# Product weights in their own order in scratch DRAM, one transfer a chunk, with the copies issued by ScalarE

## What was changed

The raw blocks and the sums now lie in one scratch tensor, `scr_q`, in the order in which the products use them, so a chunk of two products is one transfer of 4 KB a partition instead of two of 2 KB a partition. The raw blocks reach it through 33 transfers within DRAM (step `gr`), spread over the gate steps of tiles 2 and 3. The sums go there in four transfers of 128 KB a step (before: two of 256 KB). Both kinds are issued by ScalarE, where SyncE issued the stores of the sums before. The first product load waits for all of them.

```diff
+    if mt in (G_TILES[0] - 2, G_TILES[0] - 1):
+        for i in range(3 * NB):
+            slot = 4 * i // 3 - (NJ if mt == G_TILES[0] - 1 else 0)
+            if 0 <= slot < NJ:
+                fill[slot].append(("gr", mt, i))
...
+    scr_q = nc.dram_tensor("scr_q", [(len(PRODUCTS) + 1) // 2, 128, 2048], BF16, kind="Internal").ap()
-    scr_g = nc.dram_tensor("scr_g", [4, NB, 128, 2, 512], BF16, kind="Internal").ap()
...
+        def unit_d(p, n):
+
+            x = PRODUCTS.index((p, n))
+            return scr_q[x // 2][:, 1024 * (x % 2):1024 * (x % 2) + 1024]
+
+        def column_d(p, j):
+
+            return unit_d(p, j // 2)[:, 512 * (j % 2):512 * (j % 2) + 512]
...
             if kind == "q":
-                pieces = []
-                for u, (p, n) in enumerate(G_ORDER[2 * a:2 * a + 2]):
-                    at = ring[:, s, 1024 * u:1024 * u + 1024].rearrange("p (j c) -> p j c", j=2)
-                    if p < 4:
-                        c = 512 * (p - 1 + (p == 3))
-                        pieces.append((at, None, scr_gu[2 * n:2 * n + 2, :, c:c + 512].rearrange("j p c -> p j c")))
-                    else:
-                        pieces.append((at, None, scr_g[G_PLACE[p], n]))
-                return pieces
+                n = 1024 * len(PRODUCTS[2 * a:2 * a + 2])
+                return [(ring[:, s, 0:n], scr_q[a][:, 0:n])]
...
     # ScalarE
+                elif kind == "gs":
+                    a.wait_ge(dve["gm"], i + 1)
+                    for f, p in enumerate(G_PLACE):
+                        a.dma_start(out=column_d(p, i), in_=quarter(g_room[i % 5], f)).then_inc(g_out[i % 5], 16)
+                elif kind == "gr":
+                    n, f = divmod(i, 3)
+                    for j in (2 * n, 2 * n + 1):
+                        place, value = kept_at["g", j, 0]
+                        a.wait_ge(ring_kept[place], value)
+                    block = (0, 1, 3)[f]
+                    a.dma_start(out=unit_d(f + 1, n).rearrange("p (j c) -> p j c", j=2),
+                                in_=scr_gu[2 * n:2 * n + 2, :, 512 * block:512 * block + 512].rearrange("j p c -> p j c")
+                                ).then_inc(raw_out, 16)
...
     # SyncE
                     if (m, chunk[0]) == (G_TILES[0], "q"):
+                        s.wait_ge(raw_out, 16 * 3 * NB)
                         for r in range(5):
                             g_stored(s, r)
...
-                elif kind == "gs":
-                    s.wait_ge(dve["gm"], i + 1)
-                    for h in range(2):
-                        s.dma_start(out=scr_g[2 * h:2 * h + 2, i // 2, :, i % 2, :].rearrange("f p c -> p f c"),
-                                    in_=two(g_room[i % 5][:, h, :])).then_inc(g_out[i % 5], 16)
```

More of the change, by code:

```diff
@@ L40 @@
 G_PLACE = {5: 0, 7: 1, 6: 2, 4: 3}
+O_PLACE = {5: 0, 7: 1, 6: 2, 4: 3, 1: 4, 2: 5, 3: 6}
 T_PLACE = {5: 0, 4: 1, 7: 2, 6: 3}
@@ L51, in product_order @@
     return seq
-G_ORDER = product_order()
-G_AT = {pn: x for x, pn in enumerate(G_ORDER)}
-NX = len(G_ORDER)
+PRODUCTS = product_order()
+G_AT = {pn: x for x, pn in enumerate(PRODUCTS)}
+NX = len(PRODUCTS)
 W_EARLY = ((6, NB - 2), (6, NB - 1), (3, NB - 1))
@@ L239, in batches @@
         behind = {1: ["c1"], 5: ["ee"], 2: ["s0"], 6: ["c2"], 7: ["u1"], 3: ["u0", "a0"], 4: ["sg", "a1"]}
-        for x, (p, n) in enumerate(G_ORDER):
+        for x, (p, n) in enumerate(PRODUCTS):
             if x % 2 == 0:
@@ L364, in psum_plan @@
             phase = "batch"
-            p, n = G_ORDER[i]
+            p, n = PRODUCTS[i]
             if p in (1, 5):
@@ L504, in build_nc @@
         t_out = [es.enter_context(nc.semaphore(f"t_out{s}")) for s in range(4)]
+        raw_out = es.enter_context(nc.semaphore("raw_out"))
         g_out = [es.enter_context(nc.semaphore(f"g_out{s}")) for s in range(5)]
@@ L563, in rows_d, with down_d @@
             return t[(mt * 4 + b) * 128:(mt * 4 + b + 1) * 128, :]
+        def unit_d(p, n):
[3 more added lines that the diff above has]
+            return unit_d(p, j // 2)[:, 512 * (j % 2):512 * (j % 2) + 512]
+        def down_d(mt, chunk):
+            kind, a, g = chunk
+            half, kg = (a, g) if kind == "d" else ((0, g), (0, 3 + g), (1, 3 + g))[a - 1]
+            return half, kg, DN_K0[kg], DN_GROUPS[kg]
@@ L565, in chunk_d, with given_d @@
+        def given_d(k):
+            s = k % RING
+            mt, chunk = LOADS[k]
+            if chunk[0] == "g":
+                return ring[:, s, :], wgu_d[chunk[1]]
+            half, _, k0, nk = down_d(mt, chunk)
+            return ring[:, s, 0:512 * nk], wdn_d[half, :, k0:k0 + nk, :].rearrange("p k c -> p (k c)")
         def chunk_d(k):
             s = k % RING
-            mt, (kind, a, g) = LOADS[k]
+            mt, chunk = LOADS[k]
+            kind, a, g = chunk
             if kind == "g":
-                return [(ring[:, s, :], wgu_d[a], scr_gu[a])]
+                return [(ring[:, s, :], scr_gu[a])]
@@ L587, in chunk_d @@
-            return [(ring[:, s, 0:512 * nk], wdn_d[half, :, k0:k0 + nk, :].rearrange("p k c -> p (k c)"),
-                     scr_dn[half, kg, :, 0:nk, :].rearrange("p k c -> p (k c)"))]
+                return [(ring[:, s, 0:512 * nk], scr_t[T_PLACE[a], g, :, 0:nk, :].rearrange("p k c -> p (k c)"))]
+            half, kg, _, nk = down_d(mt, chunk)
+            return [(ring[:, s, 0:512 * nk], scr_dn[half, kg, :, 0:nk, :].rearrange("p k c -> p (k c)"))]
         def nw(mt):
@@ L596, in dw_value, with nb, gp_value, projected @@
             return 2 * (len(W_ORDER) * nw(mt) + W_ORDER.index((i, g))) + q + 1
[L598 to L603, removed]
+        def nb(mt, i):
+            return NB * (mt - G_TILES[0]) + i
+        def gp_value(mt, p, i):
+            return len(PRODUCTS) * (mt - G_TILES[0]) + PRODUCTS.index((p, i)) + 1
         def gated(mt):
             if mt in G_TILES:
-                return pe["gp"], NX * (mt - G_TILES[0]) + NX
+                return pe["gp"], gp_value(mt, *PRODUCTS[-1])
             return pe["gu"], NJ * (mt + 1)
+        def projected(mt):
+            return pe["o"], 4 * (mt + 1)
         def a_done(mt, k, half):
             if mt in G_TILES:
-                return pool["a1"] if half else dve["a0"], nb(mt, k // 2) + 1
+                return pool["a1"] if half else dve["a0"], NB * (mt - G_TILES[0]) + k // 2 + 1
             return dve["a"], NJ * mt + k + 1
@@ L631, in emptied @@
                 return (dve["a"] if n else act["sil"]), nth(*step)
[L632 to L635, removed]
+            if kind in ("G0", "E", "U0", "G1"):
+                return {"G0": act["s0"], "E": act["ee"], "U0": dve["a0"], "G1": act["sg"]}[kind], nb(mt, i) + 1
             if kind == "de":
@@ L653, in build_nc @@
             key = (is_cast(k), k % RING)
-            total[key] = total.get(key, 0) + 16 * len(chunk_d(k))
+            total[key] = total.get(key, 0) + 16 * (1 if is_cast(k) else len(chunk_d(k)))
             landed.append(total[key])
@@ L672, in used_up @@
             if kind == "q":
-                return pe["gp"], gp_value(mt, *G_ORDER[min(2 * a + 1, NX - 1)])
+                return pe["gp"], gp_value(mt, *PRODUCTS[min(2 * a + 1, len(PRODUCTS) - 1)])
             if kind == "w":
@@ L684, in build_nc @@
                 s = LOAD[mt, chunk] % RING
-                count[s] = count.get(s, 0) + 16
+                count[s] = count.get(s, 0) + 16 * len(chunk_d(LOAD[mt, chunk]))
                 kept_at[chunk] = kept_k[LOAD[mt, chunk]] = (s, count[s])
@@ L701, in g_stored, with g_count @@
         def g_stored(e, r):
-            e.wait_ge(g_out[r], 32 * len(range(r, NJ, 5)))
+            e.wait_ge(g_out[r], g_count(r, NJ))
+        def g_count(r, n):
+            return 64 * len(range(r, n, 5))
         def tensor_program(t):
@@ L854, in tensor_program @@
                         t.wait_ge(dve["hs"], nth("hs", mt, (5, 6, 7, 3).index(p)))
-                    rhs = {1: hT[:, 0:4, 0:256], 2: hT[:, 4:8, 0:256], 3: hS[:, 2], 4: hT[:, 4:8, 256:512],
-                           5: hS[:, 0], 6: hS[:, 1], 7: hT[:, 0:4, 256:512]}[p]
+                    bank = ps[:, BANKS[region, mt, n][0], :]
+                    part = {1: hT[:, 0:4, 0:256], 2: hT[:, 4:8, 0:256], 3: hS[:, 2], 4: hT[:, 4:8, 256:512],
+                            5: hS[:, 0], 6: hS[:, 1], 7: hT[:, 0:4, 256:512]}[p]
                     for j in range(2):
@@ L859, in tensor_program @@
                             c = 1024 * (i % 2) + 512 * j + 128 * kk
[L860 to L863, removed]
+                            ins = t.matmul(bank[:, 256 * j:256 * j + 256], lhsT=ring[:, k % RING, c:c + 128],
+                                           rhs=part[:, kk, :], start=(p in (1, 5) and j == 0 and kk == 0),
+                                           stop=(kk == 3), skip_group_check=True)
                     ins.then_inc(pe["gp"], 1)
@@ L1028, in scalar_program @@
                     if nb(mt, i) > 1:
```

(22 more changed lines are left out.)

## The computation

```python
def swiglu_ffn(h, w_gate_up, w_down):
    gu = einsum('bsd,df->bsf', h, w_gate_up)          # D = 1024 -> 2 * 2816
    gate, up = gu[..., :2816], gu[..., 2816:]
    return einsum('bsf,fd->bsd', silu(gate) * up, w_down)

h = layer_norm(alpha * x + mixer(x), ln1_g, ln1_b)    # mixer: pooling heads and spatial gating heads
y = layer_norm(alpha * h + swiglu_ffn(h, w_gate_up, w_down), ln2_g, ln2_b)
```

## Where the time went without the edit

| What | Value |
|---|---|
| time, median of 3 runs | 2344.4 us (2343.56 to 2352.5) |
| the profiled execution's own time | 2351.68 us |
| its span on the slowest core | 2349.9 us (cores: 2337.2 to 2349.9) |
| TensorE busy | 2284.7 us, 97% of the span |
| VectorE, ScalarE, GpSimd busy | 67%, 37%, 19% |
| granted TensorE clock, mean of each core | 0.995 to 0.996 |
| chain that ended last, by engine | PE 78%, DMA 12%, DVE 4% |
| from 550 to 650 us (end of tile 3's gate and up part): TensorE, VectorE, ScalarE busy, DMA share | 96.05 us, 86.23 us, 22.90 us, 0.89 |
| from 900 to 1055 us (product tiles): TensorE busy, DMA share | 153.61 of 155 us, 0.87 |

### Profiler output for the unedited kernel

One profiled execution on the slowest core, in us unless ns is written; L12 is line 12 of the kernel. 1 busy time (PEld: TensorE's weight loads), 2 busy tenths in 40 slices (PEclk: granted clock), 3 DMA queues, 4 the chain that ended last, 5 costly groups with the idle time before them and its releaser, 6 DMA issues.

```text
span 2349.9 us, 48385 instructions; the slowest of 8 cores (2337.2 to 2349.9 us)
## 1 busy us (share of the span) xinstructions
PE 2284.7 (97%) x14767; PEld 1405.7 (60%) x14767; DVE 1563.9 (67%) x2464; ACT 870.2 (37%) x1297; POOL 444.7 (19%) x507
## 2 busy tenths in 40 slices
PE   7899999999999999999999999999999999999997
PEld 3444444444457577575766757576675766757684
DVE  4753546657876777777676776776677677767654
ACT  3222222122135444343534335453443544335340
POOL 4111111001002213121221312113121221312111
PEclk9999999999999999999999999999999999999999
DMA  9889896966979889697988979789797988979893
GB/s 189 150 166 208 203 226 173 288 222 164 301 241 262 261 248 292 218 271 219 277 261 237 280 220 280 249 251 283 221 290 215 284 253 246 285 220 293 264 310 131
DMA packets 297955, 567.08 MB, mean 241 GB/s; under 512 B 26448, under 2 KB 150480, under 8 KB 297328
## 3 DMA queue, kind: packets, MB, share of 16 engines
q1 hardware_dynamic: 278816, 510.75, 69.9%
q0 software_dynamic: 18752, 52.71, 14.8%
q10 hardware_dynamic: 144, 0.52, 0.1%
HBM read 545.69 MB, written 68.16 MB: 261 GB/s over the span
## 4 chain that ended last, share of the span: by engine, by line
PE 78%; DMA 12%; DVE 4%; issue 2%; SPq 2%; ACT 0%; POOL 0%; DVEq 0%; ACTq 0%; POOLq 0%
PE ps L860 28%; PE ps L912 16%; PE ps L712 13%; PE ps L835 6%; DMA sb_ring<-scr_gu 6%; PE ps L876 5%; PE ps L812 3%; PE ps L819 2%; DMA sb_ring<-scr_g 2%; SPq L1444 1%; PE ps L726 1%; DMA sb_ring<-wpT 1%; DMA sb_ring<-w_gate_up 1%; DVE sb_hr L1072 1%; PE ps L800 1%
## 5 line engine op out<-in xcount | busy, mean ns | idle before, releaser
L860 PE MATMUL ps<-sb_hT,sb_ring 128*128 128x256 bf16 x4224 | 527.8, 273 | 6.2 <-ACT ps L1024 3.0
L860 PEld LDWEIGHTS ps<-sb_hT,sb_ring 128*128 128x128 bf16 x4224 | 408.5, 98 | 92.2 <-issue 18.2
L860 PE MATMUL ps<-sb_hS,sb_ring 128*128 128x256 bf16 x3168 | 410.4, 273 | 14.7 <-DMA sb_ring<-scr_gu 9.5
L1374 POOL TENSOR_TENSOR sb_lnst<-sb_lnst,sb_mhalf 128x1 f32<-128x1 f32 x192 | 151.3, 788 | 1193.8 <-DVE sb_lnst L1068 1170.8
L860 PEld LDWEIGHTS ps<-sb_hS,sb_ring 128*128 128x128 bf16 x3168 | 308.2, 98 | 56.0 <-issue 20.5
L835 PE MATMUL ps<-sb_hT,sb_ring 128*128 128x512 bf16 x1408 | 315.6, 383 | 12.5 <-DVE sb_aT L1208 6.9
L1402 POOL TENSOR_TENSOR sb_aT<-sb_silr,sb_pAB 128x512 bf16<-128x512 f32 x132 | 208.9, 1582 | 538.1 <-ACT sb_silr L1040 538.1
L912 PE MATMUL ps<-sb_ring,sb_aT 128*128 128x512 bf16 x1320 | 303.7, 379 | 0.0
L1040 ACT ACTIVATE sb_silr<-ps 128x512 f32<-128x512 f32 x264 | 149.6, 596 | 284.1 <-PE ps L860 272.2
L835 PEld LDWEIGHTS ps<-sb_hT,sb_ring 128*128 128x128 bf16 x1408 | 137.9, 99 | 184.5 <-issue 26.2
L1080 DVE SCALAR_TENSOR_TENSOR sb_hr<-sb_hr,ps 128x512 f32<-128x512 f32 x305 | 194.0, 680 | 72.2 <-DMA sb_hr<-x 17.9
(11 more groups left out here) (154 smaller groups left out, 2692.7 us busy)
## 6 DMA issues: line engine op xcount, KB each, us to landing
sb_ring<-scr_g SPq DMA_DIRECT2D x528, 256.0 KB, 6.1
sb_ring<-scr_gu SPq DMA_DIRECT2D x396, 256.0 KB, 6.1
sb_ring<-scr_t SPq DMA_DIRECT2D x96, 512.0 KB, 5.1
sb_ring<-scr_dn SPq DMA_DIRECT2D x92, 512.0 KB, 5.2
out<-sb_hr SPq DMA_DIRECT2D x62, 512.0 KB, 7.4
sb_hr<-x SPq DMA_DIRECT2D x61, 512.0 KB, 11.8
sb_ring<-scr_gu SPq DMA_DIRECT2D x51, 512.0 KB, 10.3
sb_ring<-w_gate_up POOLq DMA_DIRECT2D x37, 512.0 KB, 11.7
```

Of the source, the lines that this page charges most:

```text
L860: ins = t.matmul(ps[:, BANKS[region, mt, n][0], 256 * j:256 * j + 256], lhsT=ring[:, k % RING, c:c + 128], rhs=rhs[:, kk, :], start=(p in ...
L1374: g.tensor_tensor(out=lnst[:, row, 15:16], in0=lnst[:, row, 14:15], in1=mhalf[:], op=ALU.pow).then_inc(pool["rs"], 1)
```

## A guess before measuring

The prediction took TensorE, busy for 97% of the span, to bound the kernel. From 2344.4 us it took 7 us of ring waits and added 1 us for the copies and stores: about 2338 us, range 2328 to 2351 us.

## Measured

New time over old: 1.017, so slower.

The changed kernel takes 2382.98 us in the median of 4 runs, against 2345.4 us before (2344.4 us in the three runs known when the prediction was made). It is 37.6 us slower, outside the predicted range of 2328 to 2351 us; the ratio of the mean times is 1.017, with a 95% interval of 1.0147 to 1.0193. The profiled execution took 2396.1 us, with spans of 2367.6 to 2394.5 us on its cores.

A forecast was written before the change was run, and what follows sets the result against it.

The forecast's parts named there:

- TensorE's waits for ring loads in the product tiles: In the product tiles: 16.1 us in 21 waits, of which a usual run has 8 to 16 us to give back.
- The term: In the product tiles: one transfer a chunk removes somewhat over half of the ring waits, about 7 us of 16.1.
- The ratio of median landing times: Product chunks: 5.1 us for one 512 KB piece against 6.1 us for two halves, so landing shortens by about a sixth.
- The step that failed: Gate steps: 33 transfers within DRAM and the stores moved onto ScalarE, which has room, cost 1 us together.
- The rival it named: Tile 3's 22 steps: issues of 3.04 us make ScalarE 1 us late each, about 2359 us; slower by over 0.5%: 0.17.
- a busy share of 23%: Tile 3's steps of about 6.1 us: ScalarE is busy for 23% of that stretch, so it has room for issues.

## Review

### Why the prediction was wrong

The main cause of the slowdown is the 33 copies of raw weight blocks within DRAM, in the gate parts (the 22 steps of gate and up) of tiles 2 and 3. They cost about 43 to 46 us: with them left out the kernel took 2342.7 us, 5.0 us less than before on that chip, instead of 37.6 us more; and with SyncE as issuer of everything, 2377.8 us with the copies and 2331.9 us without.

**What the prediction had right.** It said that TensorE's waits for ring loads in the product tiles are all that can be won, and that one transfer a chunk removes part of them. It put the gain at 7 us of 16.1, which it called somewhat over half, though it is 43%. The layout alone, with the copies left out and the stores on SyncE as before, won 15.8 us (2331.9 against 2347.7 us on the same chip), and in the changed kernel the waits fell from 16.1 to 0.8 us on core 7. The term was less than half of what it measured. The ratio of median landing times was the wrong measure for it: the median hardly moved (6.1 us for each half, 6.0 us for the whole), and the waits came from the late chunks. Why those became rare was not tested.

**The step that failed.** The prediction charged 1 us for the "33 transfers within DRAM" and for the stores on ScalarE together, and it asked only whether ScalarE had room. It never asked whether the DMA engines had. The profile before said that they had not: from 550 to 650 us the DMA share was 0.89, and the page's slice from 587 to 646 us read nine tenths or more. The copies' engine time can be read from the traces: 4.8 us of all 16 engines a MB in tile 2's gate part, and 4.4 us with all copies moved into tile 2's down part, so their 8.65 MB need an estimated 38 to 42 us. In parts that are already nearly full this lengthens the part almost one for one: in tile 2, where ScalarE issued copies only and mostly in 0.54 us each, ScalarE's queue took 17.3% of 116.7 us, which is 20.2 us, and the gate part became 20.8 us longer on core 7. It does so through other engines: there the loads of the down weights, which SyncE issues as before, landed later (14.3 instead of 10.5 us for those into `sb_pAB`), VectorE waited 37.9 instead of 16.1 us for down weights, and TensorE waited for VectorE. In tile 3 ScalarE's silu stood behind issues that took up to 8.77 us. TensorE's waits in the two tiles rose from 5.8 to 40 us. Moving the copies into tile 2's down part, where the share was 0.47, cut their cost to 18 us with ScalarE as issuer and to about 11 us with SyncE. The Trainium skill, "DMA: Bandwidth & Descriptors", Rules for kernel authors, says that spreading DMAs over the issuing engines brings no bandwidth, since all use the same 16 DMA engines, and saves issue time alone; the case agrees, with 30.1 us of loss left when SyncE issued all.

**The rival it named.** The prediction's way to the other side was that slow issues, 3.04 us each and four or more a step, hold ScalarE, at 2359 us. The mechanism was real and was dismissed too easily: a busy share of 23% does not count the time for which ScalarE stands still during an issue. With the copies left out, the four stores a step on ScalarE still cost 10.8 us against the same stores on SyncE (2342.7 against 2331.9 us); in tile 3's gate part silus waited 54.1 us for issues on core 7, 9.9 us at the longest, and none had done so before. So this did not need the copies. The issues were not all slow, as the rival had it: added up from that run's timeline, 84 stores took 64.7 us there, 0.8 us each, and they came in bunches of up to 10.16 us for four. It is the smaller part of the loss.

**What stays open.** Why a byte of these copies takes more engine time than one of the other traffic was not settled. In tile 2's gate part before, SyncE's queue moved 24.27 MB in 81.0% of 95.9 us, 3.2 us a MB, against the copies' 4.4 to 4.8. Rows of 2 KB in place of 1 KB did not lower it (5.2 us a MB), so it is not the number of packets. Whether it is that both ends lie in DRAM was not tried, and the runs do not tell whether it is the DMA engines that are full or the DRAM behind them. Nor was a version tried without any extra copy, in which the raw blocks are stored from SBUF when they are in the ring.

### What to carry to other kernels

Price a preparatory copy by DMA engine time, in the stage where it runs, before looking at who issues it: read that stage's DMA share, and where it is near 0.9, as here, count the whole copy as added time, even if no compute engine touches it. An engine that others wait for should issue no bulk transfers in such a stage, however low its busy share. A layout that is worth 16 us in twelve tiles has to be made in a stage with room (here the down part of tile 2 still cost 11 us of it), or made out of data that is being stored anyway, which was not tried.

### What the runs showed of the hardware that was not expected

An issue on ScalarE took from 0.54 us to 8.77 us for the same 256 KB copy, and the DMA share does not tell which. In tile 2's gate part, at a share of 0.93, the 17 copies of core 7 took 9.7 us in all, and 0.54 us is the usual one, as here:

```profile
500.90 0.54 ACTq L1071 DMA_DIRECT2D scr_q<-scr_gu  x1
```

The 8.77 us came in tile 3, at 0.94, where ScalarE also issued four stores a step. With all 33 copies in tile 2's down part, three a step and no stores, they took 63.5 us, 1.9 us each, at a share of 0.88 from 490 to 560 us. So the long issues came where ScalarE had issued several transfers shortly before; that its own queue was full is the likely reading, but no run counts what was in it.

The granted clock also fell in the stages with waits. On core 7, TensorE's busy time for the same work rose from 94.32 to 100.88 us in tile 2's gate part, at a granted clock of 0.94 instead of 1.00, and from 94.65 to 102.26 us in tile 3's, at 0.92: 14.2 of the 45.8 us lost there. On core 1, the slowest of the profiled execution, the clock stayed low after the waits, between the levels of 1.2 and 2.4 GHz, although TensorE was then busy all the time; columns as in the tables by stage:

```profile
420.00:480.00 60.00, 48.09 (x195) 20.09 (x194) 29.60 (x54) 7.80 (x12) 1.11 (x2) 0.89 0.96 273
480.00:540.00 60.00, 56.86 (x231) 24.13 (x229) 24.24 (x47) 11.98 (x16) 1.64 (x3) 0.79 0.87 243
540.00:570.00 30.00, 30.00 (x122) 12.71 (x120) 15.67 (x29) 4.31 (x7) 2.69 (x10) 0.81 0.26 84
570.00:600.00 30.00, 30.00 (x127) 13.02 (x126) 18.65 (x36) 5.96 (x9) 3.13 (x9) 0.81 0.30 89
```

It waited 11.9 of 60 us at first, and stayed at 0.81 through two stretches with no wait at all; the rows do not show what held it there. Six of the other seven cores read 1.00 from 540 to 570 us, and in the other three runs no core's mean clock is under 0.986, against 0.979 on this one. So this is hardly a part of the 37.6 us of the median; it may be a part of the 13 us by which that execution exceeds it.
